# A decoder layer in float32 on one core: the second norm and the expert routing put into one block, the router's bias loaded earlier, and the order of two transfers exchanged

### What is the reference?

```python
# attention and RWKV-7 give `mixed`; then
x = x + gt1 * mixed                                         # mixed = concat(...) @ w_out
h2 = (rmsnorm(x, lp['norm2']) * (1.0 + sc2) + sh2).reshape(B * T, D)
eid, ew = hier_route(h2, w_rg, b_rg, w_re, b_re)            # top-1 of 4 groups, top-2 of its 8 experts
ffn = moe_ffn(h2, eid, ew, lp['w_gate'], lp['w_up'], lp['w_down'])   # 32 experts, 3 x 4 MB of weights each
x = x + gt2 * ffn

def rmsnorm(x, g):
    return x * rsqrt(mean(x * x, axis=-1) + NORM_EPS) * g

def compress_blocks(rows, w1, pe, w2):                      # for the keys and for the values
    ...                                                     # silu(sum over 32 positions of rows @ w1[p] + pe) @ w2
```

### Which lines change?

The sums of squares are formed during the output projection: ScalarE squares each finished tile, VectorE adds the squares up, and TensorE needs two matmuls at the end. The norm and the routing share one block and go by four tiles: VectorE multiplies a group, ScalarE scales its prompt tokens, VectorE its sample tokens. The router's matmuls take the router's 36 columns as the stationary side, so there are 16 over 288 tokens in place of 48 over 36 columns, with even and odd tiles in two halves of a bank; six pairs of small matmuls add the halves, turn them and add the bias. The transposes of the rows, which came ahead of the router's matmuls, now stand behind them. The first expert's weights are asked for at the start of the joined block. The router's bias is loaded during the recurrence. In the block of the group norm, the state stores stand behind the load of the compression's first key matrix.

```diff
--- before.py
+++ after.py
@@ phase_scan @@
+                dve.memset(k.router_bias[:, :], 0.0).then_inc(k.s_no_bias, 1)
...
+                sp.wait_ge(k.s_no_bias, 1)
+                sp.dma_start(k.router_bias[0:1, 0:NGRP], A["b_router_group"]).then_inc(k.s_wrt, 16)
+                sp.dma_start(k.router_bias[0:1, NGRP:NL], A["b_router_expert"]).then_inc(k.s_wrt, 16)
@@ phase_groupnorm @@
-                for b in range(NB):
-                    sp.dma_start(A["wkv_sample"][0, b].rearrange("h i j -> i h j"),
-                                 k.state_rows[b // 2][64 * (b % 2):64 * (b % 2) + 64, :].rearrange("i (h j) -> i h j", j=64))\
-                        .then_inc(k.s_state_out, 16)
                 sp.dma_start(k.ptab, A["page_table"].rearrange("b n -> (b n)").rearrange("(o n) -> o n", o=1)
                              .to_broadcast([P, NB * N_PAGES])).then_inc(k.s_tab, 16)
                 for i, (a, b) in enumerate(((A["cmp_k_w1"], A["cmp_k_w2"]), (A["cmp_v_w1"], A["cmp_v_w2"]))):
                     sp.dma_start(k.c_w2[:, i, :], b[0]).then_inc(k.s_c_w, 16)
                     if i:
+
+                        for b in range(NB):
+                            sp.dma_start(A["wkv_sample"][0, b].rearrange("h i j -> i h j"),
+                                         k.state_rows[b // 2][64 * (b % 2):64 * (b % 2) + 64, :].rearrange("i (h j) -> i h j", j=64))\
+                                .then_inc(k.s_state_out, 16)
                         sp.wait_ge(k.s_state_out, 16 * (NB + 1))
                     sp.dma_start(k.c_w1[i], a[0].rearrange("s d e -> d s e")).then_inc(k.s_c_w, 16)
@@ phase_out @@
+                pe.wait_ge(s_sum, KT - 1)
+                pe.matmul(k.bank[4][:, 0:NT], k.ones[:, :], total[:, :], start=True, stop=False)
+                pe.wait_ge(s_sq, KT)
+                pe.matmul(k.bank[4][:, 0:NT], k.ones[:, :], sq[:, (KT - 1) % 2, :], start=False, stop=True)
+
+            @block.scalar
+            def _(act):
+                act.activation(spare[:, :], k.eps[:, 0:1], ACT.Sqrt)
+                for m in range(KT):
+                    act.wait_ge(s_add, m + 1)
+                    if m >= 2:
+                        act.wait_ge(s_sum, m - 1)
+                    act.activation(sq[:, m % 2, :], k.xT[:, m, :], ACT.Square).then_inc(s_sq, 1)
...
                 for m in range(KT):
+                    if 2 <= m < KT - 1:
+                        square_added(m - 2)
                     dve.wait_ge(s_tile, m + 1)
                     ps = k.bank[m % 4]
                     add_gated(k, dve, inner, m, ps[:, 0:TP], ps[:, TP:NT], 32, part[:, m % 2, :]).then_inc(s_add, 1)
+                    if m == KT - 2:
+                        square_added(m - 1)
+                        square_added(m)
@@ phase_route @@
             @block.sync
             def _(sp):
-                sp.wait_ge(s_i, 1)
-                sp.dma_start(bias[0:1, 0:NGRP], A["b_router_group"]).then_inc(s_w, 16)
-                sp.dma_start(bias[0:1, NGRP:NL], A["b_router_expert"]).then_inc(s_w, 16)
                 load_expert(k, A, sp, 0)
...
             @block.tensor
             def _(pe):
+                pe.wait_ge(k.s_wrt, 96)
+                for t in range(KT):
+                    pe.wait_ge(s_pr, t + 1)
+                    if t % G == 0:
+                        pe.wait_ge(s_sa, t // G + 1)
+                    j = t % 2
+                    ins = pe.matmul(k.bank[0][64 * j:64 * j + NL, 0:NT], w(t), k.h2T[:, t, :], start=(t < 2), stop=(t >= KT - 2))
+                ins.then_inc(s_lp, 1)
+                pe.wait_ge(s_pc, 2)
+                pe.wait_ge(s_bo, 1)
+                for i, (at, r) in enumerate(ROWS):
+                    pe.matmul(k.bank[1][0:r, 64 * i:64 * i + NL], k.ones[:, 0:r], bias[:, :], start=True, stop=False)
+                    ins = pe.matmul(k.bank[1][0:r, 64 * i:64 * i + NL], part[:, at:at + r], both[:, :], start=False, stop=True)
+                ins.then_inc(s_l, 1)
...
-                pe.wait_ge(k.s_wrt, 64)
-                pe.wait_ge(s_w, 32)
-                for i, (at, r) in enumerate(ROWS):
-                    pe.matmul(k.bank[i][0:r, 0:NL], k.ones[:, 0:r], bias[:, :], start=True, stop=False)
-                    for t in range(KT):
-                        ins = pe.matmul(k.bank[i][0:r, 0:NL], k.h2T[:, t, at:at + r], w(t), start=False,
-                                        stop=(t == KT - 1))
-                    ins.then_inc(s_l, 1)
+                for n in range(4 * NTT):
+                    rows_turned(n)
                 pe.wait_ge(s_m, 1)
...
             @block.scalar
             def _(act):
-                act.wait_ge(s_z, 1)
-                for n in range(4 * NTT):
+                act.activation(sd[:, :], k.bank[4][:, 0:NT], ACT.Sqrt, bias=k.eps[:, 0:1], scale=1.0 / D).then_inc(s_sd, 1)
+                act.wait_ge(s_g, 1)
+                for t in range(KT):
+                    act.wait_ge(s_gn, t // G + 1)
+                    act.activation(k.h2T[:, t, 0:TP], tmp[:, t, 0:TP], ACT.Identity, bias=k.mod[:, 48 + t, 0:1],
+                                   scale=g[:, t, 0:1]).then_inc(s_pr, 1)
+
+                def rows_copied(n):
...
+                act.wait_ge(s_z, 1)
+                for n in range(6):
+                    rows_copied(n)
                 act.wait_ge(s_v1, 1)
                 act.activation(cand[:, :, 0:NGRP], gd[:, :, :], ACT.Exp).then_inc(s_e, 1)
+                for n in range(6, 9):
+                    rows_copied(n)
                 act.wait_ge(s_v2, 1)
                 act.activation(r1[:, :, 4:5], r1[:, :, 3:4], ACT.Exp).then_inc(s_e, 1)
+                for n in range(9, 4 * NTT):
+                    rows_copied(n)
...
+                dve.wait_ge(s_sd, 1)
+                step(dve.reciprocal(rstd[:, :], sd[:, :]))
+                dve.wait_ge(s_g, 1)
+                for q in range(KT // G):
...
+                    dve.tensor_tensor(tmp[:, tiles, :], k.xT[:, tiles, :], rstd[:, :].unsqueeze(1).to_broadcast([P, G, NT]),
+                                      ALU.mult).then_inc(s_gn, 1)
+                    dve.wait_ge(s_gn, q + 1)
+                    step(dve.tensor_tensor(samples(tmp), samples(tmp), by_t(g[:, tiles, 1:NC]), ALU.mult))
+                    dve.tensor_tensor(samples(k.h2T), samples(tmp), by_t(k.mod[:, 48 + q * G:48 + (q + 1) * G, 1:NC]),
+                                      ALU.add).then_inc(s_sa, 1)
```

More of the change, by code:

```diff
@@ L96, in persistent @@
     k.steps = Steps(k.sem("dve_step"))
-    k.s_norm, k.norms = [k.sem("norm_" + n) for n in ("squared", "summed", "rooted")], 0
+    k.s_norm = [k.sem("norm_" + n) for n in ("squared", "summed", "rooted")]
     k.ident = k.sb("ident", [P, P])
@@ L2316, in phase_out @@
         part = k.sb("gated", [P, 2, NS], F32, c)
+        sq, total, spare = k.sb("o_square", [P, 2, NT], F32, c), k.sb("o_squares", [P, NT], F32, c), k.sb("o_spare", [P, 1], F32, c)
         s_tile = k.sem("o_tile_multiplied")
         s_add = k.sem("o_tile_added")
+        s_sq, s_sum = k.sem("o_tile_squared"), k.sem("o_square_added")
         with nc.Block() as block:
@@ L2340, in _, with square_added @@
                 inner = k.steps.chain(dve)
+                def square_added(m):
+                    dve.wait_ge(s_sq, m + 1)
+                    if m == 0:
+                        dve.tensor_copy(total[:, :], sq[:, 0, :]).then_inc(s_sum, 1)
+                    else:
+                        dve.wait_ge(s_sum, m)
+                        dve.tensor_tensor(total[:, :], total[:, :], sq[:, m % 2, :], ALU.add).then_inc(s_sum, 1)
                 for m in range(KT):
+                    if 2 <= m < KT - 1:
+                        square_added(m - 2)
                     dve.wait_ge(s_tile, m + 1)
@@ L2371, in phase_route @@
         sb = lambda name, shape, dt=F32: k.sb(name, shape, dt, c)
-        w, bias = (lambda t: k.wrt[2 * t // KT][:, t % (KT // 2), :]), sb("router_bias", [P, NL])
+        w, bias = (lambda t: k.wrt[2 * t // KT][:, t % (KT // 2), :]), k.router_bias
         L = sb("logits", [P, NTT, NL])
@@ L2381, in phase_route @@
         onum, ef = k.onum, k.ef
-        s_w, s_i, s_rows = k.sem("r_bias_landed"), k.sem("r_constants"), k.sem("r_rows_copied")
+        s_i, s_rows = k.sem("r_constants"), k.sem("r_rows_copied")
         s_l, s_e, s_rank, s_p = (k.sem("r_logits"), k.sem("r_exps"), k.sem("r_ranks"),
@@ L2386, in phase_route @@
         s_z = k.sem("r_sample_rows_zeroed")
+        G = 4
+        tmp, rstd, sd, g = sb("g_tmp", [P, KT, NT]), sb("g_rstd", [P, NT]), sb("g_sd", [P, NT]), sb("g_gain", [P, KT, NC])
+        part, both = rstd, sb("both_halves", [P, NL])
+        s_sd, s_gn, s_g, s_pr, s_sa, s_lp, s_pc, s_bo = (k.sem("r_" + n) for n in (
+            "rooted", "group_normed", "gains_made", "prompt_scaled", "samples_scaled", "logit_parts", "parts_copied", "halves_made"))
         with nc.Block() as block:
@@ L2397, in _ @@
                 f = dict(allow_small_or_imprecise_dtypes=True)
```

(39 more changed lines are left out.)

### What does the profiler show before the change?

The page is one execution under the profiler, slowest core; times in us unless marked ns, Lnnn a source line. Parts: engine busy times, 40 slices in busy tenths (PEclk is TensorE's granted clock), DMA queues, the critical chain, the costliest instruction groups (busy, mean ns, idle before and its releaser), DMA issues. The chain is left out here.

```text
span 2661.5 us, 48885 instructions
## 1 busy us (share of the span) xinstructions
PE 2322.6 (87%) x21073; PEld 1675.2 (63%) x21073; DVE 729.0 (27%) x2022; ACT 328.0 (12%) x744; POOL 73.2 (3%) x124
## 2 busy tenths in 40 slices
PE   5899999799999867786776986999999989999996
PEld 4576677677777666765544765556665656655663
DVE  1111111400141144445654124221121111222115
ACT  1001100201210000013321001101010100010101
POOL 0000000000000000001011001000000000000000
PEclk9999999899999967676978996999999999999998
DMA  9887885613344420026568106999999999999990
GB/s 324 341 320 271 335 336 198 179 64 127 116 130 132 118 81 5 5 58 151 190 253 339 66 0 256 426 425 422 419 427 420 425 424 422 423 426 419 421 405 37
DMA packets 205117, 687.64 MB, mean 258 GB/s; under 512 B 38986, under 2 KB 85019, under 8 KB 165371
## 3 DMA queue, kind: packets, MB, share of 16 engines
q1 hardware_dynamic: 195746, 642.59, 61.9%
q0 software_dynamic: 7056, 38.29, 4.3%
q10 hardware_dynamic: 2180, 4.76, 0.5%
HBM read 687.16 MB, written 19.86 MB: 266 GB/s over the span
## 5 line engine op out<-in xcount | busy, mean ns | idle before, releaser
L2711 PE MATMUL bank<-sb_gate_w,sb_x_picked 128*64 128x256 f32 x2048 | 331.7, 390 | 53.2 <-DMA sb_up_w<-in_w_up_dram 53.2
L690 PE MATMUL bank<-sb_hT,sb_sample_kv 128*128 128x296 f32 (+1 forms) x1408 | 355.4, 412 | 12.3 <-PEq L494 12.3
L2711 PE MATMUL bank<-sb_up_w,sb_x_picked 128*64 128x256 f32 x2048 | 329.8, 388 | 0.0
L690 PEld LDWEIGHTS bank<-sb_hT,sb_sample_kv 128*128 128x128 f32 x1408 | 268.1, 191 | 94.6 <-issue 17.7
L2711 PEld LDWEIGHTS bank<-sb_gate_w,sb_x_picked 128*64 128x64 f32 x2048 | 174.7, 141 | 126.3 <-issue 83.1
L2736 PE MATMUL bank<-sb_down_w,sb_hiddenT 128*64 128x512 f32 x1024 | 226.8, 595 | 9.0 <-ACT sb_x_picked L2793 9.0
L469 PE MATMUL bank<-sb_cmp_xT,sb_cmp_w 128*128 128x254 f32 x1024 | 223.3, 379 | 6.6 <-ACT sb_cmp_xT L241 5.8
L469 PEld LDWEIGHTS bank<-sb_cmp_xT,sb_cmp_w 128*128 128x128 f32 x1024 | 193.3, 190 | 38.1 <-ACT sb_cmp_xT L241 8.3
L2711 PEld LDWEIGHTS bank<-sb_up_w,sb_x_picked 128*64 128x64 f32 x2048 | 178.4, 141 | 50.6 <-issue 3.8
L2863 DVE TENSOR_TENSOR sb_hidden<-sb_hidden,bank 128x256 f32<-128x256 f32 x32 | 13.5, 421 | 685.8 <-ACT sb_hidden L2801 685.8
L2736 PEld LDWEIGHTS bank<-sb_down_w,sb_hiddenT 128*64 128x64 f32 x1024 | 84.2, 137 | 128.9 <-issue 115.3
(11 more groups left out here) (563 smaller groups left out, 2367.7 us busy)
## 6 DMA issues: line engine op xcount, KB each, us to landing
sb_gate_w<-in_w_gate_dram SPq DMA_DIRECT2D x64, 2048.0 KB, 16.6
sb_up_w<-in_w_up_dram SPq DMA_DIRECT2D x64, 2048.0 KB, 21.1
sb_down_w<-in_w_down_dram SPq DMA_DIRECT2D x64, 2048.0 KB
sb_w_ada<-in_w_ada_dram SPq DMA_DIRECT2D x48, 2048.0 KB, 10.9
sb_sample_kv<-in_w_in_dram SPq DMA_DIRECT2D x22, 2048.0 KB, 8.1
sb_sample_kv<-in_cache_cmp_kv_dram SPq DMA_DIRECT2D x128, 256.0 KB, 7.4
sb_sample_kv<-in_w_out_dram SPq DMA_DIRECT2D x16, 1024.0 KB, 10.9
sb_sample_kv<-in_state_win_kv_dram SPq DMA_DIRECT2D x8, 1024.0 KB, 17.1
```

The lines of the kernel that those rows point to most:

```text
L690: ins = pe.matmul(bank[j % 4][:, 0:wide], ch[:, t, j % 2 * P:(j % 2 + 1) * P], hT[:, t, 0:wide], start=(t == 0), stop=(t == KT - 1))
L2711: ins = pe.matmul(bank[b][64 * half:64 * half + 64, col:col + 256], x[:, t, b * 64:b * 64 + 64], w[i][:, t % CK, half * 256:half * 256 + 256],
```

### How long did it take before?

| what | value |
|---|---|
| time, median of 3 (lowest to highest) | 2665.42 us (2658.54 to 2666.04) |
| profiled execution: its time, and the span of its trace | 2663.28 us, 2661.5 us |
| busy share of the span: TensorE, VectorE, ScalarE, GpSimd | 87%, 27%, 12%, 3% |
| `norm_block`: 16 squares on VectorE; their sums on TensorE | 5.99 us; 8.03 us, ending with the root's start at 1589.82 |
| `norm_block`: reciprocal from 1590.42; one multiply for all 16 tiles; 16 scalings of 128x256 | 1.95 us; 4.96 us; 5.25 us |
| `phase_route`: 12 copies of transposed rows on ScalarE | 6.1 us |
| `phase_route`: first row store asked for; third one | 1608.47; 1613.38 |
| expert 0's six weight transfers of 2 MB, asked for from | 1605.24 to 1608.2 |
| granted TensorE clock: 1580-1590, 1590-1600, 1600-1610, 1610-1620, 1620-1650 | 1.00, 0.68, 0.64, 0.88, 0.50 |
| the state stores, asked for in | 1179.86 to 1189.3 |
| first matrix of the compression, keys; values: asked for at | 1191.70; 1198.11 |
| DMA share from 1182 to 1192; from 1192 to 1194; from 1194 to 1208 | 0.96 to 1.08; 0.56; 1.01 to 1.07 |

### What did the forecast say?

The experts' weights were taken to bound the kernel from about 1660 us; 19 us earlier at the experts less 2 us lost in the compression made 17 us, so 2648 us, range 2638 to 2657.

### What happened to the run time?

New time over old: 0.9928, so faster.

The changed kernel took 2642.78 us (median of 4, 2631.28 to 2657.95) beside 2665.50 us before (median of 4, 2658.54 to 2666.04). The ratio is 0.9928, 95% interval 0.9901 to 0.9954: about 19 us less, with 12 to 26 in the interval. The execution that was profiled is the longest of the four, 2657.95 us with a span of 2656.2, only 5.3 less than the span before.

What follows compares the result with a forecast made beforehand.

Steps and rivals of the forecast that it cites:

- The sums of squares: Before the root's start at 1589.8: squares and sums shrink to one square and one matmul, about 7 us less.
- the end moves with their start: Experts: their weights bound the kernel from about 1660 us, DMA share 1.01, so the end moves with the first expert matmul.
- From the reciprocal to the logits: Reciprocal's end to last logits, 30 us before: scaling by groups overlaps the router's matmuls, leaving 13 us at full clock.
- the 20 us for half clock: Reciprocal's end to last logits: estimated length with TensorE at half clock, beside 13 us at full clock.
- the forecast 17 to 24: Router: the logits come 17 to 24 us earlier, from shorter squares and scaling that overlaps the router's matmuls.
- The row stores: Ahead of the gather: three stores beside expert 0's load land near 1620, so the gather starts near 1621, not 1638.1.
- The gather without company: Gather ahead of the experts: without company it lands a little faster; net at the experts 19 us earlier.
- The compression: TensorE's wait for the value matrix: it is asked for only after the state stores have landed, 2 us later.
- DMA to be full from 1182 on: Compression: DMA was full from 1182 on, so exchanging the order of transfers frees nothing.
- The prediction's sentence against itself: Whole kernel: half clock throughout, last store 18 us late, value matrix 8 us late, slightly slower stream give 2674 us.

### Why was the prediction right?

The prediction was 2648 us, 17 less, in a range from 2638 to 2657; measured were 2642.78, and 19 less by the ratio 0.9928 (0.9901 to 0.9954). The direction and the size came out, the terms only in part.

**The main cause.** The time between the last residual tile and the first expert matmul fell from 68.6 to 46.6 us. The experts behind it run on a full DMA stream (share 1.01 at 424 to 425 GB/s) and take 1012.0 us before and 1012.6 after, so the end moves with their start, to within 3 us over all traces (1009.1 to 1012.6). 22.0 us of 2661.5 would be a ratio of 0.9917, within the measured interval. With the state stores put back to their old place the kernel still ran at 0.9941 (0.9919 to 0.9962) of the time before, with a chain of 46.9 us; with nothing but the state stores moved it ran at 1.0017 (0.9999 to 1.0036), with a chain of 68.4 us. The gain is in the joined block and the hidden squares. No run takes these two apart, nor the earlier load of the bias; their shares below are read from the traces. (For the bias, the trace before shows no wait: TensorE came to its first matmul right behind the transposes, at 1611.43.)

**The sums of squares** were to give about 7 us. The reciprocal starts 2.1 us after the last residual tile in place of 9.5: 7.4.

**From the reciprocal to the logits** the prediction had 13 us at full clock and 20 at half, in place of 30. It took 13.4 in place of 30.6. But the step behind the estimate was not right: the 13 us were worked out from TensorE, which had needed 8.0 us at full clock for sixteen sums of the same width. With the transposes of the rows put back ahead of the router, so that all tiles were ready, its 16 matmuls took only 4.1 us at full clock. In the changed kernel ScalarE's 16 scalings (7.97 us) set the pace, and TensorE kept up with them even at a clock of 0.50 (1604 to 1608), so by this trace the 20 us for half clock were too much. That ScalarE needs the same 8 us is luck. With the 7.4, the logits came 24.6 us earlier, just beyond the forecast 17 to 24. With the router's operands turned back the same stretch took 24.1 us, all of it at 1.2 GHz; with the transposes ahead of the router it took 23.8. Both parts were needed for the logits. At the first expert matmul the turned operands are worth 5.8 us (chain 52.4 without them) and the later transposes 4.3 (50.9), of which 1.0 was left at the end of the program.

**The row stores** were to take some of that back, with the gather starting 40 us after the last residual tile; it started at 38.3. Its indices were ready at 31.9, so 24.5 us of gain became 18.9. The reason was right too: when a third of expert 0's weights was held back until the stores had landed, the last store took 4.0 us in place of 11.6. (Holding the weights back gained nothing in the chain, 48.9 us, as they then ran beside the gather.) The Trainium skill, "DMA: Bandwidth & Descriptors", section "Issuing engines are not separate DMA queues", says that transfers asked for by different engines run on the same 16 DMA engines and interleave; by that rule, the trace agrees (ScalarE's stores, SyncE's weights, 4.0 and 11.6 us).

**The gather without company** came to 2 us in the prediction's sum (19 at the experts, 17 at the gather's start); this term was sized too small, as it landed in 4.5 us in place of 7.7, which is 3.2. Together the chain gave 22.0 where the prediction had 19.

**The compression** was to lose 2 us, for the value matrix is asked for only after the stores have landed. That was right. Its first matmul came 33.4 us after the end of the states' turning, in place of 30.7; against the changed kernel with the stores put back (31.0) it is 2.3 us, and with only the stores moved 2.7. Counted from the start of the turning, the loss looks like 1 us (37.1 beside 36.1), but there the 32 transposes took 3.71 us at clock 1.00 in one trace and 5.38 at 0.60 in the other. The prediction took DMA to be full from 1182 on before; it was, but for two us (share 0.56 from 1192 to 1194), and in no trace did the new order shorten the stretch (32.8 to 33.5 us in five, beside 30.7 and 31.0 with the old one).

**What the prediction did not name** is how far the clock moves the rest. The profiled execution of the changed kernel lost 15.3 us between the start of the prompt attention and the last residual tile (367.5 beside 352.2), all of it ahead of the output projection's tiles, in code that nothing had changed. Three kernels with the same instructions up to there took 354.4 to 357.4. So this is no fixed cost of the change. The changed kernel's four times spread over 27 us, and they go with their mean clock (0.920, 0.923, 0.926 and 0.930 from the longest to the shortest), though only the longest has a trace to show where. That loss is why one pair of profiled runs (-5.3 us) would have shown a quarter of the gain. The prediction's sentence against itself, half clock throughout with late stores and a late value matrix, did not come about: the clock was at 1.00 from 1608 to 1620, and though it was at 0.50 from 1624 to 1640, little of the chain there is TensorE's; the last store took 11.6 us, not 18, and the compression lost 2.6, not 8.

**What stays open** is what decides the clock in the prompt attention from one execution to the next. No run here changes it on purpose. Nor is it settled whether the new order of the transfers makes a long stretch more frequent: the two long traces (367.5, and 364.9 with only the stores moved) had it, and the two with the old order took 352.2 and 357.5. With only the stores moved, the interval allows at most 0.36% for it and the late value matrix together.

### What carries over to other kernels?

Follow a serial chain between two busy stages to every input of its last step: here the gather needs indices and rows, and speeding up one by 24 us gave 19 because the other became the last. A transfer that the chain waits for should not share the DMA engines with a prefetch that nobody needs yet; but holding the prefetch back by a fixed step only helps if the next transfer of the chain is not the one it then meets. Where the granted clock differs from one execution to the next, compare stretches from one event to the next and not absolute times, and look at the stretches that the change can't touch first.

### What did the runs show of the hardware?

- The same instructions, from the prompt attention to the last residual tile, took 354.4, 354.5, 357.4 and 367.5 us in four traces; the mean clock from 1240 to 1320 was 0.80, 0.82, 0.78 and 0.65 there. The Trainium skill, "TensorE: Matmul & The Clock Gate", section "What's actually happening", says that the monitor behind the clock runs freely and is not reset when a kernel starts. That would let equal programs meet it at different points; no run here shows that this is the cause.
- TensorE came to full clock on float32 transposes alone. In the kernel with the transposes ahead of the router it stood idle for 12.3 us, and then ran nothing but transposes from 1596.3 to 1603.4:

```profile
1592.00:1596.00 4.00, 0.00 (x0) 0.00 (x0) 2.78 (x7) 4.00 (x9) 0.20 (x1) 0.50 1.02 438
1596.00:1600.00 4.00, 3.67 (x21) 3.68 (x22) 0.00 (x0) 2.26 (x5) 0.00 (x0) 0.60 0.98 422
1600.00:1604.00 4.00, 4.00 (x35) 2.79 (x35) 0.00 (x0) 3.16 (x7) 0.00 (x0) 1.00 1.09 416
```

  The clock is 0.50 before, 0.60 in the first four us and 1.00 after that. The Trainium skill, "TensorE: Matmul & The Clock Gate", section "Part 4: PE-mode transpose", says that full clock doesn't engage for transposes; here it did, and the measurement decides.
- A 256 KB row store took from 18.0 to 4.0 us from issue to landing beside expert 0's weights, depending on how many of them were still under way, and 2.7 us where they had all landed (in the kernel with the router's matmuls turned back). The same 1 MB gather took 9.7, 7.7 or 4.5 us.
- Sixteen float32 matmuls of 288 columns took 8.0 us at full clock with the 128 columns of ones as the stationary side, and 4.1 us with the router's 36 columns, even and odd tiles in two halves of a bank. Which of these differences halves the time no run shows.
